# Decode rows of an RWKV-7 mixer: the state step moved from the end of the kernel into the loop over channel tiles

**Profiler page.** One profiled execution on the slowest core, in us unless ns is written; L12 is line 12 of the kernel. 1 busy time (PEld: TensorE's weight loads), 2 busy tenths in 40 slices (PEclk: granted clock), 3 DMA queues, 4 the chain that ended last, 5 costly groups with the idle time before them and its releaser, 6 DMA issues. The chain is left out here.

```text
span 880.0 us, 17338 instructions
## 1 busy us (share of the span) xinstructions
PE 763.8 (87%) x6935; PEld 541.7 (62%) x6935; DVE 412.1 (47%) x930; ACT 176.2 (20%) x427; POOL 74.8 (9%) x70
## 2 busy tenths in 40 slices
PE   3699999999999999999999999665589979877974
PEld 1467877777777877778777775323575545434531
DVE  3134454465465464564564657994323313212224
ACT  3131221312403312313213122002101001000003
POOL 0000000000000000000000007980000000000000
PEclk9999999999999999999999999795589989989988
DMA  9933523424225125224233250202899999999993
GB/s 276 260 97 102 142 73 101 119 57 140 74 72 147 52 69 146 74 77 139 72 100 119 52 187 23 74 4 105 363 420 416 420 417 419 417 420 421 417 407 126
DMA packets 110121, 167.55 MB, mean 190 GB/s; under 512 B 7569, under 2 KB 91883, under 8 KB 97916
## 3 DMA queue, kind: packets, MB, share of 16 engines
q1 hardware_dynamic: 106380, 158.96, 51.3%
q0 software_dynamic: 1664, 4.98, 1.5%
q10 hardware_dynamic: 2032, 2.98, 1.1%
HBM read 158.48 MB, written 8.43 MB: 190 GB/s over the span
## 5 line engine op out<-in xcount | busy, mean ns | idle before, releaser
L274 PE MATMUL bank<-room,wall 128*128 128x264 f32 (+1 forms) x1152 | 289.1, 398 | 13.6 <-PEq L139 8.3
L274 PEld LDWEIGHTS bank<-room,wall 128*128 128x128 f32 x1152 | 212.1, 191 | 64.2 <-issue 18.5
L1654 PE MATMUL bank<-ring,xg 128*32 128x256 f32 x1024 | 71.8, 430 | 25.9 <-DMA ring<-in_expert_w_gate_dram 23.6
L1654 PEld LDWEIGHTS bank<-ring,xg 128*32 128x32 f32 x1024 | 39.8, 123 | 59.6 <-issue 39.4
L1626 PE MATMUL bank<-G,xn 128*128 128x128 f32 x384 | 47.0, 284 | 3.0 <-DVE G L1869 3.0
L1626 PEld LDWEIGHTS bank<-G,xn 128*128 128x128 f32 x384 | 45.5, 199 | 3.3 <-issue 3.1
L1690 PE MATMUL bank<-ysb,SW 128*128 128x512 f32 (+1 forms) x84 | 39.9, 610 | 0.0
L274 PE MATMUL bank<-wall,merged 128*128 128x512 f32 (+1 forms) x128 | 36.8, 601 | 2.5 <-DVE merged L1374 2.5
L1162 POOL DMA_DIRECT2D out_rwkv_p_dram<-zout x8 | 4.9, 617 | 371.2 <-ACT zout L869 370.5
L1677 PE MATMUL bank<-ring,hT 128*32 128x512 f32 x256 | 29.3, 595 | 6.2 <-ACT hT L1754 6.2
L1885 DVE TENSOR_TENSOR x<-x,bank 128x512 f32<-128x512 f32 (+1 forms) x42 | 28.7, 684 | 9.4 <-PE bank L1690 9.4
(11 more groups left out here) (369 smaller groups left out, 1185.1 us busy)
## 6 DMA issues: line engine op xcount, KB each, us to landing
wall<-in_w_in_dram SPq DMA_DIRECT2D x72, 512.0 KB, 3.9
ring<-in_expert_w_gate_dram SPq DMA_DIRECT2D x32, 1024.0 KB, 26.7
ring<-in_expert_w_up_dram SPq DMA_DIRECT2D x32, 1024.0 KB, 26.8
ring<-in_expert_w_down_dram SPq DMA_DIRECT2D x28, 1024.0 KB, 26.6
room<-in_state_ret_dram SPq DMA_DIRECT2D x8, 512.0 KB, 4.8
out_ret_s_dram<-room POOLq DMA_DIRECT2D x8, 512.0 KB, 3.4
wall<-in_w_out_dram SPq DMA_DIRECT2D x8, 512.0 KB, 3.5
ring<-in_expert_w_down_dram SPq DMA_DIRECT2D x8, 512.0 KB, 15.2
```

What stands on the lines that cost most here:

```text
L274: return nc.tensor.matmul(out, lhsT, rhs, start=start, stop=stop, skip_group_check=loose)
L1654: last = mm((GB, UB)[m][quad(i), 0:DE], xg[q % 2][:, kk, quad(i)], place(stage * QE + i)[:, kk * DE:(kk + 1) * DE], start=(kk == 0), stop= ...
```

**Starting point.**

| what | us |
|---|---|
| median of three runs (883.0 to 883.9) | 883.46 |
| the profiled execution | 881.67 |
| its span, first to last instruction | 880.0 |
| the expert block, 612 to 880 | 268 |

**Task.**

```python
def step(S, inp):
    r_t, w_t, k_t, v_t, a_t, b_t = inp
    sa = jnp.einsum('bhij,bhj->bhi', S, a_t)
    S = S * w_t[:, :, None, :] + sa[..., None] * b_t[:, :, None, :] + v_t[..., None] * k_t[:, :, None, :]
    return S, jnp.einsum('bhij,bhj->bhi', S, r_t)
...
y = _head_norm(y, RWKV_GN_EPS) * lnx_w + lnx_b
o_rwkv = (y + bonus) * g
merged = gate_a * o_ret + gate_b * o_rwkv
x = x + merged @ w_out;  x = x + moe(rmsnorm(x))
```

**Modification.**

- **State step in the loop.** Pass `n` of the back half now also does the RWKV step of the decode rows for its pair of heads. The state of a pair lies in `st` as 128 partitions (head, value) by 8 rows by 64 keys. Five vectors of the tile (`sv`) are transposed by PE at the end of the front half, copied by ACT to `svt`, sent to DRAM by SP (`scr_rows`) and read back as a broadcast to 64 partitions for each head (`vbc`, two DMAs of 640 KB each). POOL does the seven products and sums of 128x512 (`state_pass`), and DVE the two sums over keys (`row_sum(1)` behind `w3`, `row_sum(2)` behind `zf`). POOL also writes the new state out, waits for that, and loads the next pair's. POOL's list has this ahead of `out_pass`.
- **Behind the loop** stay only the norm and the merge: `sy` is written by `row_sum(2)` directly. `pe_samples_in`, `vec`, the halving additions, `y1`, `scr_y`, `ytok` and its transposes are gone. SP's list has `spread_rows` at the end of every pass of the loop and in its tail.
- **Outer products** of the retention update: keys and values of the decode rows are laid out by twos at partitions 0, 32, 64, 96 (`krx`, `vrx`), and four matmuls 2 deep with 256 columns, each at its own 32 rows and into its own bank, take the place of two 8 deep with 512 columns. `vdiag` is 128x256 in place of 8x1024, and `snew` four instructions in place of two.
- **Low-rank matmuls:** decay and rate get weight tiles of their own, padded with zeros to 128 rows; the decay matmul stands right behind the RK projection, and its tanh ahead of the copies of the back half on ACT. The gate's second part is padded to 128 rows too.
- **Decay masks** are loaded one head a pass (`rdec`, 192 KB) in the loop and no longer all in the prologue.

The core of the diff:

```diff
+        NROW = 5
+        sv, vsm = buf("sv", [P, P // B, B]), buf("vsm", [P, B])
+        svt = buf("svt", [NROW * B, P])
+        vbc = buf("vbc", [P, NROW, B, HD])
+        st, prod = buf("st", [P, B, HD]), buf("prod", [P, B, HD])
...
             if front:
                 project(pe, i, U_RK, 1)
+                done(pe, "stage_lora", i)
+                bank_free(pe, i, U_W)
+                mm(pe, pj[1][:, 0:T], wst["w"][:], lwa[:], True, True).then_inc(sem("projected"), 1)
...
-                done(pe, "stage_lora", i)
-                bank_free(pe, i, U_W)
-                mm(pe, pj[1][:, 0:T], wst["w"][0:LORA, :], lwa[0:LORA, :], True, True).then_inc(sem("projected"), 1)
                 bank_free(pe, i, U_A)
-                mm(pe, pj[0][:, 0:T], wst["w"][LORA:P, :], lwa[LORA:P, :], True, True).then_inc(sem("projected"), 1)
+                mm(pe, pj[0][:, 0:T], wst["a"][:], lwa[:], True, True).then_inc(sem("projected"), 1)
...
-                vflat = vdiag[:].rearrange("b c d -> b (c d)")
-                mm(pe, M[0][:, :], ks8[:, 0, :], vflat[:, 0:512], True, True)
-                mm(pe, M[3][:, :], ks8[:, 0, :], vflat[:, 512:1024], True, True).then_inc(sem("kv_mm"), 1)
+                for j in range(PAIRS):
+                    two = slice(j * 32, j * 32 + 2)
+                    last = mm(pe, M[j][:, 0:2 * P], ks8[two, 0, :], vdiag[two].rearrange("r b d -> r (b d)"), True, True)
+                last.then_inc(sem("kv_mm"), 1)
...
+                done(pe, "sv_ready", i)
+                nc.tensor.transpose(M[1][:, 0:P], sv[:].rearrange("p m b -> p (m b)"), ident[:]).then_inc(sem("svt_mm"), 1)
                 project(pe, i, U_GB, 1)
...
+                done(act, "svt_mm", i)
+                last_pass(act, "scr_sent", 16 * i)
+                A.copy(svt[:], M[1][0:NROW * B, 0:P]).then_inc(sem("svt_ready"), 1)
...
+            def row_sum(at):
+                out = sa[:] if at == 1 else sy[:, bass.ds(n - 1, 1), :].rearrange("p o b -> p (o b)")
+                dve.wait_ge(sem("row_prod"), 2 * n + (at - 2))
+                V.tensor_reduce(out, prod[:], AX_X, add).then_inc(sem("row_sum"), 1)
...
-                for half, bank in enumerate((M[0], M[3])):
-                    bs = slice(4 * half, 4 * half + 4)
-                    last = V.scalar_tensor_tensor(out=snew[:, bs, :], in0=sin_[:, bs, :], scalar=dcol[:, 2:3], in1=v4(bank), op0=mult, op1=add)
+                for j in range(PAIRS):
+                    bs = slice(2 * j, 2 * j + 2)
+                    last = V.scalar_tensor_tensor(out=snew[:, bs, :], in0=sin_[:, bs, :], scalar=dcol[:, 2:3],
+                                                  in1=M[j][:, 0:2 * P].rearrange("p (b v) -> p b v", b=2), op0=mult, op1=add)
...
+                done(dve, "rows_free", i)
+                V.tensor_copy(vsm[:], vx[:, TP:T])
+                for m, src in enumerate((r, ep, kmod, kk, ba)):
+                    last = V.tensor_copy(sv[:, m, :], src[:, TP:T])
+                last.then_inc(sem("sv_ready"), 1)
...
+        def spread_rows(sp, n):
+            past(sp, "svt_ready", n)
+            past(sp, "rows_free", n)
+            sp.dma_start(scr_rows.rearrange("h m b k -> (m b) h k"), svt[:].rearrange("p (h k) -> p h k", h=2)).then_inc(sem("scr_sent"), 16)
+            sp.wait_ge(sem("scr_sent"), 16 * n)
+            for h in range(2):
+                sp.dma_start(vbc[HALF[h]].rearrange("p m b k -> p (m b k)"),
+                             scr_rows[h].rearrange("m b k -> (m b k)").partition_broadcast(HD)).then_inc(sem("vbc_in"), 16)
...
+        def state_pass(pool, n):
+            pool.wait_ge(sem("st_in"), 16 * n)
+            pool.wait_ge(sem("vbc_in"), 32 * n)
+            past(pool, "sv_ready", n)
+            then(G.tensor_tensor(prod[:], st[:], key(3), mult))
+            pool.sem_inc(sem("row_prod"), 1)
+            summed(1)
+            then(G.tensor_tensor(st[:], st[:], key(1), mult))
+            then(G.tensor_tensor(prod[:], by_row(sa[:]), key(4), mult))
+            then(G.tensor_tensor(st[:], st[:], prod[:], sub))
+            then(G.tensor_tensor(prod[:], by_row(vsm[:]), key(2), mult))
+            then(G.tensor_tensor(st[:], st[:], prod[:], add))
+            then(G.tensor_tensor(prod[:], st[:], key(0), mult))
+            pool.sem_inc(sem("row_prod"), 1)
+            summed(2)
+            pool.sem_inc(sem("rows_free"), 1)
+            pool.dma_start(pair_state(o["rwkv_s"][0], n - 1), st[:]).then_inc(sem("st_sent"), 16)
+            pool.wait_ge(sem("st_sent"), 16 * n)
+            if not isinstance(n, int):
+                state_in(pool, n)
...
-            pe.wait_ge(sem("ytok_in"), 16)
-            for kk_ in range(KT):
-                last = nc.tensor.transpose(psum[6][:, kk_ * B:(kk_ + 1) * B], ytok[:, kk_ * P:(kk_ + 1) * P], ident[0:B, 0:B])
-            last.then_inc(sem("sy_mm"), 1)
+            pe.wait_ge(sem("rows_free"), KT + 1)
```

More of the change, by code:

```diff
@@ L356, in _ @@
                 nc.vector.memset(prow[:], 0.0).then_inc(sem("prow_zero"), 1)
+                nc.vector.memset(lgb[:], 0.0).then_inc(sem("lgb_zero"), 1)
                 nc.vector.memset(stat[:], 1.0).then_inc(sem("stat_zero"), 1)
@@ L1393, in _ @@
             def _(pool):
+                nc.gpsimd.memset(krx[:], 0.0)
+                nc.gpsimd.memset(sv[:], 0.0)
+                nc.gpsimd.memset(vrx[:], 0.0)
+                for n in ("w", "a", "gb"):
+                    nc.gpsimd.memset(wst[n][:], 0.0)
                 for m in mshift:
```

247 lines of the change are left out of this document (92 added, 155 removed).

**Estimate beforehand.** PE was taken to bound the loop and DMA the expert block, which moves as a whole. Prologue -3.7, eight passes -9.4 and the end -14.0 sum to -27.1, giving a median of 856.4 us, range 848 to 867.

**After the run.** Faster: a run takes 3.8% less time than it did.

| what | before | after |
|---|---|---|
| median, us | 883.68 (883.0 to 884.79) | 850.33 (849.82 to 851.27) |
| the profiled execution, us | 881.67 | 851.27 |
| its span, us | 880.0 | 849.7 |

The changed kernel is faster: 0.9623 of the time before, 95% interval 0.9606 to 0.9639. The forecast was 856.4, the range 848 to 867.

The account below looks back on a forecast made before the run.

Parts of the forecast that it names:

- Prologue: Before PE's first projection: 1.5 MB of masks fewer to load saves 3.7 us once (bounds 2 and 5.4).
- Outer products: Each loop pass: four matmuls side by side bring start to `snew` reading from 3.79 to 2.8 us, -1.0 a pass.
- Low-rank: Each loop pass: decay matmul moved behind RK saves 0.3 us (bounds -0.6 and 0); padded gate matmul counts zero.
- Transpose of `sv`: Each loop pass: PE's new transpose of the decode vectors costs 0.13 us.
- State step in the loop: Broadcast, POOL products and DVE sums inside each pass lie beside other work and cost 0.
- Behind the last front half: From the last back half to the expert block: wide DVE and POOL steps go, -14.0 us (bounds -9 and -17).
- (5): Rival: PE's clock stays up in the prologue and `w_out_samples`, 2 to 3 us each, 851 us; chance 0.06.
- The median: Whole kernel: profiled execution becomes 854.6 us; the median, lying 1.79 above it before, becomes 856.4 us.
- (1): Rival: the four outer products run one after the other, a loss of 0.3 a pass, 866.8 us; chance 0.11.
- (2): Rival: POOL's products reach DVE's path, 1.2 us a pass in 7 passes, 864.8 us; chance 0.12.
- (3): Rival: the prologue does not shorten, the first tiles' landing being bound otherwise, 860.1 us; chance 0.04.
- (4): Rival: broadcast lands late; 16 us free, slower than before from 20, 982 us at 34; chance 0.04.

Follow-up runs that it names:

- best_first_tile: Kernel best, with the prologue waiting for only the first of nine weight tiles, PE for the others in the first pass: 845.60 us, ratio 0.9578.
- best: Changed kernel with decode norm beside `w_out`, prompt norm tile by tile, `snew` read in four parts, `krx` and gate copies later: 845.05 us, ratio 0.9579.
- state_move_only: Changed kernel with outer products, low-rank matmuls and prologue mask load put back, leaving only the state step's move: 866.22 us, ratio 0.9816.
- no_state: Changed kernel without the broadcast, POOL's products and sums, and DVE's two sums over keys in every pass: 852.02 us, ratio 0.9652.
- one_row_group: Changed kernel with all four outer products read from rows 0 and 1, so one row group (results wrong): 859.31 us, ratio 0.9734.
- broadcast_x3: Changed kernel with the broadcast of the five vectors done three times, one after the other: 934.11 us, ratio 1.0570.

**Why the prediction held, step by step.**

**Prologue, -3.7.** The size is near on average (-3.0; -2.25 in the two profiles compared), the steps behind it are not, and that is luck. The bytes were priced at 290 GB/s, the rate of the last stretch: 5.4 us. They cost 3.0. The sum came out near since the other limit, DVE at 38.26, capped it at 3.7; and that is not the limit either. SP's wait was to vanish and DVE to be last. The wait stayed as long as it was, 3.6 us in place of 3.4; what came earlier is its beginning, since SP issues its last write at 36.21 us in place of 38.60. In best_first_tile, too, DVE ends at 38.11 and SP's wait at 39.6.

**Outer products, -1.0.** Right, with its mechanism: 1.04 by undoing it. The prediction had 0.65 for four side by side and 1.9 for one after the other; the rows give 0.64 and 1.92. The stretch reads 2.57 us for the 2.8 worked out, and the wait for `snew`, 0.2 there, is worth the 0.14 that best gained. The ratio of 1.92 to 0.64 is 3.0. The Trainium skill, "TensorE: Matmul & The Clock Gate", section "Measured speedup vs the span model", has 3.07 for four row groups 32 deep; the trace agrees for 2 deep and 256 columns.

**Low-rank, -0.3.** Mis-sized: 0.61. The decay's place was right (0.29). The step that failed is "zero" for the padded gate, argued from the 0.34 us that the bonus matmul's load waits for `kr`. That is a row of PEld, and a wait there is not PE's: the 0.21 came in full. The 0.11 of R's projection behind a change of shape was left out.

**Transpose of `sv`, +0.13.** 0.14 in the rows (326.63 to the next matmul at 326.77), and 0.06 a pass for the whole state step in state_move_only. The loop's three terms as measured, 1.04 and 0.61 less 0.06, make 12.7 us in eight passes; the stage measured 12.3, the prediction had 9.4.

**State step in the loop, 0.** Right by no_state and state_move_only, and with room to spare.

**Behind the last front half, -14.0.** -15.5. `w_out` starts 37.71 us after the last pass's transposes in place of 41.21, -3.5 for -3.0. From its end to `w_out_samples` 4.78 us in place of 16.23, -11.45 for -11.0. `w_out_samples` took 5.33 in place of 6.29, -0.96 where the sum has 0 (the prediction has it as rival (5)). From there to the expert block it is 4.06 for 4.04. `w_out` itself took 0.36 longer.

**The median.** The prediction carried the 1.79 between the profiled execution and the median of before over to after. The spans gave 3.2 more than predicted, the medians 6.1: 2.9 us of the difference are where the two profiled executions lie among the runs. The 3.2 are 2.9 from the loop and 1.5 from the end, which gave more than they were priced at, 0.2 from the expert block, and 1.5 the other way from the prologue.

**The rivals.** (1), one after the other, is what one_row_group shows, at 1.24 a pass where 1.3 was worked out. (2), POOL's products on DVE's path, did not come with six products; with twelve it costs 0.60 a pass and not 1.2, on `krx`. The rule weighed with it, from the Trainium skill, "SBUF — State Buffer", section "Who interferes with whom", agrees with the trace for operations with two SBUF inputs (`ba` 1.38 in place of 0.43). For `tensor_scalar` no run shows it: the `max` at 351.97 starts ahead of POOL's product at 352.13 in every pass and overlaps it by 0.13 us, at lengths of 0.29 and 1.27, and a product with no DVE operation beside its start takes 1.26 (343.90). No run has the two the other way round. (3) did not come, the prologue is 3.0 shorter. (4), the broadcast, has its mechanism and its place as worked out, and its 16 us of free time are near what the runs show: at 16.7 the first product cost 3.6 us in all passes together. That the kernel is slower than before from about 20 was not run as such; at 25.3 it is, by 10.6 us a pass against a gain of 33 us in 8 passes. The landing itself was never near it: the first product starts 8.6 us after the issue. (5) came in half: the granted clock in `w_out_samples` was 0.68 in place of 0.57, which goes with its 0.96, while around the first projection (40 to 45 us) it was 0.55, no higher than the 0.57 of before. Why it was higher in `w_out_samples` no run separates.

**What to carry to other kernels.**

A chain that stands alone at the end is worth its whole length, and moving it under a full engine costs next to nothing as long as each step has a place where its engine waits anyway; here 0.06 us a pass bought 15.5 at the end. Read a wait in the rows of the matmuls, not of the weight loads, before giving it a price: three such waits were taken away here and brought a quarter of what they were priced at, all of it at one of them. And price bytes that are taken out of a queue by what comes behind them, over several profiles, since the first projection alone scattered over 2.4 us between profiles of the same prologue.

**What the runs showed of the hardware.**

- Four float32 matmuls 2 deep with 256 columns, into four banks, take 0.64 us in four row groups and 1.92 in one (one_row_group).
- A product on POOL takes 1.27 us for 128x512 with two full operands and 1.04 where one operand is a column repeated along the row (353.48 and 355.95 in the changed kernel's pass).
- While POOL ran products, DVE operations with two SBUF operands took longer, a small one too: `krx` (8 columns) 0.77 us for 0.17, `qr` 1.29 for 0.43, `ba` 1.38 for 0.43. A reciprocal of 128x264 under two products took 1.80, as without them.
- A 32 KB write issued behind nine weight tiles (4.7 MB) on the same queue was waited for 3.7 us (best_first_tile), about as long as the tiles themselves in the other kernels (3.4 to 3.6).
- In a pass of broadcast_x3 with 8.06 us of idle PE, the same work took PE 2.57 us longer, at a granted clock of 0.93 in place of 1.00.
